# Mixing stage, sample frames: four heads in the four column parts of TensorE, block by block

## The edit

In `values(0)` and `values(1)` the loops over heads and key blocks change places, and head h writes PSUM partitions 32h to 32h+31, the h-th column part of TensorE, in place of partitions 0 to 31. `outputs(0)` does the same for the recurrent outputs, with first the four products of 32 rows and then the four of 128 rows. What reads these PSUM tiles follows: one VectorE copy of 32 partitions becomes four that shift rows, the four ScalarE sums of squares become one on 128 partitions, GpSimd works on one column, and the gate values of the sample arrive by four transfers, one per head, on shifted partitions.

```diff
--- before.py
+++ after.py
@@ -459,7 +459,10 @@
                 for z in ("v", "g"):
                     sp.dma_start(early[z][:, 0:2, :], scratch[z][0:OWN, :].rearrange("(t p) n -> p t n", p=P)
                                  ).then_inc(loaded["v"], 16)
-                    sp.dma_start(early[z][0:NEW, 2, :], scratch[z][OWN:C0, :]).then_inc(loaded["v"], 16)
+                sp.dma_start(early["v"][0:NEW, 2, :], scratch["v"][OWN:C0, :]).then_inc(loaded["v"], 16)
+                for h in range(H):
+                    sp.dma_start(early["g"][h * NEW:(h + 1) * NEW, 2, 0:P], scratch["g"][OWN:C0, h * P:(h + 1) * P]
+                                 ).then_inc(loaded["v"], 16)
         for i in range(NO):
             sp.wait_ge(stored[i], stored_count(max(k for k in range(NU) if k % NO == i)))
 
@@ -1286,6 +1289,7 @@
         return ap.rearrange("p h (b t) -> p h b t", t=2 * m)[:, :, :, m:2 * m]
 
     flat = lambda ap: ap.rearrange("p a b -> p (a b)")
+    quarter = lambda h: slice(h * NEW, (h + 1) * NEW)
     block = keep["block"]
 
     @block.sync
@@ -1308,11 +1312,11 @@
         nc.gpsimd.memset(mhalf[:, :], -0.5).then_inc(init, 1)
         pool.wait_ge(init, 5)
         for n, t in enumerate(OUT):
-            r = r_of(t)
+            w = 1 if n == 0 else H
             pool.wait_ge(so_ready, n + 1)
-            nc.gpsimd.tensor_scalar(rs[0:r, t, :], so[0:r, t, :], 1.0 / P, EPS, ALU.mult, ALU.add).then_inc(rsm_ready, 1)
+            nc.gpsimd.tensor_scalar(rs[:, t, 0:w], so[:, t, 0:w], 1.0 / P, EPS, ALU.mult, ALU.add).then_inc(rsm_ready, 1)
             pool.wait_ge(rsm_ready, n + 1)
-            nc.gpsimd.tensor_tensor(rs[0:r, t, :], rs[0:r, t, :], mhalf[0:r, :], ALU.pow).then_inc(rs_ready, 1)
+            nc.gpsimd.tensor_tensor(rs[:, t, 0:w], rs[:, t, 0:w], mhalf[:, 0:w], ALU.pow).then_inc(rs_ready, 1)
 
     @block.scalar
     def _(act):
@@ -1340,6 +1344,9 @@
             t = OUT[n]
             r = r_of(t)
             act.wait_ge(o_done, n + 1)
+            if n == 0:
+                nc.scalar.activation(on[:, 2, 0:P], psA[2][:, 0, :], ACT.Square, accum_out=so[:, 2, 0:1]).then_inc(so_ready, 1)
+                return
             for h in range(H):
                 last = nc.scalar.activation(on[0:r, t, h * P:(h + 1) * P], psA[t][0:r, h, :], ACT.Square,
                                             accum_out=so[0:r, t, h:h + 1])
@@ -1451,7 +1458,14 @@
             r = r_of(t)
             dve.wait_ge(rs_ready, n + 1)
             if n == 0:
-                dve.wait_ge(loaded["v"], 64)
+                dve.wait_ge(loaded["v"], 112)
+                for h in range(H):
+                    s = quarter(h)
+                    last = nc.vector.scalar_tensor_tensor(out=mixed[2][0:NEW, 2 * WH + h * P:2 * WH + (h + 1) * P],
+                                                          in0=psA[2][s, 0, :], scalar=rs[s, 2, 0:1], in1=g[s, 2, 0:P],
+                                                          op0=ALU.mult, op1=ALU.mult)
+                last.then_inc(mixed_c, 1)
+                return
             for h in range(H):
                 c = slice(h * P, (h + 1) * P)
                 last = nc.vector.scalar_tensor_tensor(out=mixed[t][0:r, 2 * WH + h * P:2 * WH + (h + 1) * P], in0=psA[t][0:r, h, :],
@@ -1489,8 +1503,10 @@
         for turn in range(2, NUNIT):
             if turn == 4:
                 dve.wait_ge(av_done, 2)
-                nc.vector.tensor_copy(mixed[2][0:NEW, 0:2 * WH].rearrange("p (a h d) -> p a h d", a=2, d=DH), psO[0:NEW, :, :, :]
-                                      ).then_inc(o_out, 1)
+                for h in range(H):
+                    dst = mixed[2][0:NEW, 0:2 * WH].rearrange("p (a h d) -> p a h d", a=2, d=DH)[:, :, h, :]
+                    last = nc.vector.tensor_copy(dst, psO[quarter(h), :, 0, :])
+                last.then_inc(o_out, 1)
             if turn == 3:
                 nc.vector.tensor_copy(whole[:, 0, :], tot[8][:, :, 0])
                 nc.vector.tensor_copy(whole[:, 1, :], tot[5][:, :, OWN >> 5])
@@ -1611,12 +1627,12 @@
                                             kvB[:, t + b, WH + h * DH:WH + (h + 1) * DH], start=b == 0, stop=b == 4)
             else:
                 cache, new = (cacheA, kvAs) if j == SA else (cacheB, kvBs)
-                for h in range(H):
-                    c = slice(WH + h * DH, WH + (h + 1) * DH)
-                    for b in range(5):
-                        r = P if b < 4 else NEW
+                for b in range(5):
+                    r = P if b < 4 else NEW
+                    for h in range(H):
+                        c = slice(WH + h * DH, WH + (h + 1) * DH)
                         vals = cache[:, b, c] if b < 4 else new[0:NEW, c]
-                        last = nc.tensor.matmul(psO[0:NEW, j, h, :], wT[j % 2][0:r, b, h * NEW:(h + 1) * NEW], vals,
+                        last = nc.tensor.matmul(psO[quarter(h), j, 0, :], wT[j % 2][0:r, b, quarter(h)], vals,
                                                 start=b == 0, stop=b == 4)
             last.then_inc(av_done, 1)
 
@@ -1626,19 +1642,27 @@
             r = r_of(t)
             if n == 0:
                 pe.wait_ge(taken_s, 6)
-                pe.wait_ge(loaded["v"], 64)
+                pe.wait_ge(loaded["v"], 112)
                 pe.wait_ge(loaded["s"], 16)
             elif n == 1:
                 pe.wait_ge(taken, LEVELS - 1)
                 pe.wait_ge(crossed, 1)
             else:
                 pe.wait_ge(qp_ready, LEVELS - 1)
+            if n == 0:
+                for h in range(H):
+                    nc.tensor.matmul(psA[2][quarter(h), 0, :], At[2][0:NEW, h, 0:NEW], v[0:NEW, 2, h * P:(h + 1) * P],
+                                     start=True, stop=False)
+                for h in range(H):
+                    last = nc.tensor.matmul(psA[2][quarter(h), 0, :], seg(qp, 2)[:, h, :], Ss[:, h, :], start=False, stop=True)
+                last.then_inc(o_done, 1)
+                return
             for h in range(H):
                 c = slice(h * P, (h + 1) * P)
                 nc.tensor.matmul(psA[t][0:r, h, :], At[t][0:r, h, 0:r], v[0:r, t, c], start=True, stop=False)
                 if t == 1:
                     nc.tensor.matmul(psA[t][:, h, :], Ax[:, h, :], v[:, 0, c], start=False, stop=False)
-                last = nc.tensor.matmul(psA[t][0:r, h, :], seg(qp, t)[:, h, :], (Ss if t == 2 else state0)[:, h, :],
+                last = nc.tensor.matmul(psA[t][0:r, h, :], seg(qp, t)[:, h, :], state0[:, h, :],
                                         start=False, stop=True)
             last.then_inc(o_done, 1)
 
```

## The program it belongs to

```python
# A: stick-breaking attention on 512 cached rows and 32 new ones
out_a = jnp.einsum('bhqk,bkhd->bqhd', w, v)          # q: 32 frames, k: 544 rows, d: 64
# B: softmax attention on 512 cached rows and 32 new ones
out_b = jnp.einsum('bhqk,bkhd->bqhd', p, v)          # same shapes
# C: gated linear recurrence, one block of 32 frames, state S of 128 x 128 per head
o = jnp.einsum('bhij,bjhv->bihv', A, v) + jnp.einsum('bihk,bhkv->bihv', q * jnp.exp(G), S)
oc = rmsnorm(o, onorm_c).reshape(B, T, W_C) * jax.nn.silu(gc)
mixed = jnp.concatenate([oa.reshape(B, T, W_A), ob.reshape(B, T, W_B), oc], axis=-1)
h = x + jnp.einsum('bte,ed->btd', mixed, w_o)        # then RMSNorm and a squared-ReLU MLP
```

## The kernel as it stood

| | |
|---|---|
| time before, median of 3 | 756.49 us (756.46 to 759.25) |
| the profiled execution's own time | 755.99 us |
| its span, slowest core (core 3) | 754.2 us |
| spans of the eight cores | 747.8 to 754.2 us |
| mean granted TensorE clock of the cores | 0.991 to 1.000 |
| busy over the span, TensorE matmul / VectorE / ScalarE / GpSimd | 96% / 55% / 44% / 14% |

### Profiler output for the unedited kernel

One profiled execution on the slowest core, in us unless ns is written; L12 is line 12 of the kernel. 1 busy time (PEld: TensorE's weight loads), 2 busy tenths in 40 slices (PEclk: granted clock), 3 DMA queues, 4 the chain that ended last, 5 costly groups with the idle time before them and its releaser, 6 DMA issues.

```text
span 754.2 us, 12945 instructions; the slowest of 8 cores (747.8 to 754.2 us)
## 1 busy us (share of the span) xinstructions
PE 727.5 (96%) x5136; PEld 653.4 (87%) x5136; DVE 417.8 (55%) x834; ACT 330.8 (44%) x629; POOL 104.9 (14%) x159
## 2 busy tenths in 40 slices
PE   6898989999899999999999999999999999999998
PEld 4776769888798887979889798788999999999998
DVE  4557564454827363635637367667567666654351
ACT  5734644333444343443335144445456556543321
POOL 0001121332212212213222212100100000000000
PEclk8999999999999999999999999999999999999999
DMA  8945821305030303012020036901355555456550
GB/s 247 328 170 169 253 83 62 130 15 196 1 109 4 112 1 94 20 48 66 1 84 1 2 119 186 346 8 55 115 180 185 174 196 190 168 184 200 197 188 15
DMA packets 34812, 92.44 MB, mean 123 GB/s; under 512 B 3296, under 2 KB 19552, under 8 KB 29760
## 3 DMA queue, kind: packets, MB, share of 16 engines
q1 hardware_dynamic: 29712, 85.18, 34.8%
q10 hardware_dynamic: 5040, 6.43, 2.4%
HBM read 83.59 MB, written 8.01 MB: 121 GB/s over the span
## 4 chain that ended last, share of the span: by engine, by line
PE 80%; DVE 2%; issue 2%; ACT 1%; POOL 0%; ACTq 0%; DVEq 0%; POOLq 0%
PE p_psP L293 24%; PE m_psZ L1927 13%; PE m_psW L1927 13%; PE p_psP L1104 11%; PE p_psO L1025 2%; PE p_psW L1013 2%; PE p_psZ L1001 2%; PE p_psS L977 2%; PE m_psA L1582 1%; PE m_psO L1610 1%; PE p_psT L962 1%; PE p_psK L989 1%; DVE p_wlo L736 1%; PE m_psZ L1539 1%; PE m_psW L1597 1%
## 5 line engine op out<-in xcount | busy, mean ns | idle before, releaser
L293 PE MATMUL p_psP<-p_whi,p_xhi 128*128 128x512 f32 x320 | 128.9, 403 | 1.1 <-DVE p_ob L819 1.1
L293 PE MATMUL p_psP<-p_whi,p_xlo 128*128 128x512 f32 x320 | 126.2, 394 | 0.0
L293 PE MATMUL p_psP<-p_wlo,p_xhi 128*128 128x512 f32 x320 | 125.8, 393 | 0.0
L92 ACT ACTIVATE r_whi<-r_wst 128x1024 fp32r<-128x1024 f32 x72 | 73.9, 1049 | 47.9 <-DMA r_wst<-in_w_ff 47.9
L1104 PE MATMUL p_psP<-p_xhi,p_whi 128*128 128x256 f32 (+1 forms) x288 | 86.1, 299 | 6.3 <-DVE p_ob L787 3.0
L99 DVE TENSOR_TENSOR r_wlo<-r_wst,r_whi 128x1024 fp32r<-128x1024 f32 x72 | 85.9, 1219 | 0.0
L1104 PE MATMUL p_psP<-p_xhi,p_wlo 128*128 128x256 f32 (+1 forms) x288 | 83.5, 290 | 0.0
L1104 PE MATMUL p_psP<-p_xlo,p_whi 128*128 128x256 f32 (+1 forms) x288 | 82.9, 288 | 0.0
L293 PEld LDWEIGHTS p_psP<-p_whi,p_xhi 128*128 128x128 f32 x320 | 60.2, 188 | 15.2 <-DVE p_ob L819 1.6
L293 PEld LDWEIGHTS p_psP<-p_whi,p_xlo 128*128 128x128 f32 x320 | 60.1, 188 | 14.1
L293 PEld LDWEIGHTS p_psP<-p_wlo,p_xhi 128*128 128x128 f32 x320 | 60.3, 189 | 12.7
(11 more groups left out here) (310 smaller groups left out, 1776.6 us busy)
## 6 DMA issues: line engine op xcount, KB each, us to landing
r_wst<-in_w_ff SPq DMA_DIRECT2D x36, 1024.0 KB, 4.9
p_wst<-in_w_in SPq DMA_DIRECT2D x32, 512.0 KB, 10.3
p_nat<-in_np SPq DMA_DIRECT2D x14, 512.0 KB, 3.7
p_xst<-in_xp SPq DMA_DIRECT2D x14, 512.0 KB, 6.0
e_bias<-in_bias SPq DMA_DIRECT2D x2, 1280.0 KB, 12.2
scratch_b<-p_ob ACTq DMA_DIRECT2D x6, 256.0 KB, 2.2
e_kvB<-scratch_b SPq DMA_DIRECT2D x1, 1536.0 KB, 8.1
p_xst<-in_x SPq DMA_DIRECT2D x4, 288.0 KB, 8.2
```

The costliest lines, as they stand in the source:

```text
L92: self.nc.scalar.activation(self.whi[z][:, e, :, :], self.wst[z][:, e, :, :], ACT.Copy).then_inc(self.whi_ready, 1)
L293: return nc.tensor.matmul(bank(n)[0:rows(units[n]), :], lhs, rhs, start=start, stop=stop)
```

## Timing with the edit

New time over old: 1.0032, so close to no change.

The changed kernel takes 760.91 us (median of 20 runs), the kernel before 758.17 us (20 runs beside it): ratio 1.0032, 95% interval 1.002 to 1.0044. It is slightly slower, where 752.8 us was forecast. The profiled execution took 756.71 us, its slowest core 754.9 us (core 4); it is the fastest of the twenty, so its trace shows the loss smaller than it mostly is.

The account below looks back on a forecast made before the run. TensorE's program order was taken to bound the mixing stage. Savings of 2.1 us (values of B) and 2.0 us (recurrent outputs) make 4.1, less 0.4 for gaps closing late leaves 3.7: 752.8 us, range 751.2 to 756.3.

Parts of the forecast that it names:

- The bound of the stage: Mixing stage: TensorE's program order was taken as the bound, the chain of waits running through it almost without a break.
- The price of a product in a column part: Attention B's cached values: about 20 ns per instruction, so 0.8 us in place of 3.05, which would save 2.25.
- The recurrent outputs: Sample's recurrent outputs on TensorE: some 0.7 us with one switch of row height in place of 2.7, saving 2.0.
- The limit by VectorE: Next recurrence level: waits for VectorE's take ending at 499.10, TensorE there at about 498.9, so 2.1 us of saving count.
- VectorE's copy: VectorE, in a gap before its next reduction: one copy of 0.68 us becomes four of about 0.28, 0.45 us more.
- the 0.4 us given back for gaps that close late: Whole kernel: 0.4 us taken off the summed saving of 4.1 us, which leaves 3.7.
- Time saved ahead of it becomes a wait: Attention A's values: off the chain, as TensorE waits for VectorE's normalisation ending at 493.26 us; no saving counted.
- The weight of the risk: Ahead of attention B's transposes: non-overlapping products and longer idle time costing TensorE granted clock; slower, chance 0.07.
- the time named for this case, 760.5 us: Slower ending: products don't overlap, idle time costs granted clock, VectorE's longer copy on the path; 760.5 us, chance 0.07.

## Afterwards

### Why the prediction was wrong

**Main cause.** The change makes TensorE finish attention A's values early, at a place where it then has to wait for VectorE. Its idle time ahead of attention B's transposes grows from 0.4 to 2.7 us, and behind that gap its granted clock falls from 1.00 (2.4 GHz) to 0.50 (1.2 GHz) while the mixing stage still has 35 us of unbroken TensorE work to do. With the values of A alone put back to head by head, the gap and the fall were gone and the kernel took 753.04 us against 756.78 before (ratio 0.993); with them left fast and the gap filled by redundant copies of the same products it took 752.58. With A cut to a fifth in the kernel before, and nothing else changed, a gap of 2.95 us alone made it 10 us slower (766.81 against 756.78).

**The bound of the stage: right.** The forecast took TensorE's order of work as the bound. With the clock kept up, the stage from B's scores to the join went from 44.86 to 40.56 us on all cores, which is what the two shortened groups give.

**The price of a product in a column part: right for B's values.** 20 ns for each instruction had been read from two groups that already alternated between column parts, which made 0.8 us for the values of B. Measured at full clock, with the values of A alone put back: 0.74 us against 3.05. The recurrent outputs were put at 0.7 us and took 0.71, against 2.67. That size has no working in the forecast: 16 instructions took 44 ns each, where 20 ns would have made 0.3 us, so that it came out so closely is in part luck. The Trainium skill, TensorE: Matmul & The Clock Gate, section "Why this matters for your kernels", says that products of few columns run at the same time when each writes its own 32 PSUM partitions; the trace agrees (76 ns for each instruction became 18.5).

**The limit by VectorE: misread, at a small price.** The forecast counted only 2.1 of the 2.25 us saved on B's values, because the next level of the recurrence would wait for VectorE's take of the level before it. It doesn't: with the values of A alone put back, that level starts at 500.12 us and VectorE's take ends at 500.35. In the program the level waits for the two multiplications ahead of the take, and only its last third for the sample's part of the take. 2.3 us were gained there. VectorE's copy grew from 0.68 to 1.17 us, as foreseen, and held nobody up. Of the 0.4 us given back for gaps that close late nothing was seen: the stage became 4.3 us shorter, and that kernel is 3.9 to 6.6 us faster than the kernel before by the interval of its ratio, where 3.7 was forecast.

**"Time saved ahead of it becomes a wait": the step that failed.** The values of A were rightly put off the critical path, and their saving was priced at zero. It was not zero: the longer wait itself costs. Ahead of the wait 2.3 us were saved that no one needed. Behind it, on the slowest core of the first profile, the level of the recurrence took 3.90 us instead of 2.14, the transposes 1.33 instead of 0.76 and the scores 1.17 instead of 0.64. The loss ate all of the 4.3 us on that core (stage 44.99 us, against 44.86 in the kernel before and 40.56 without the fall), and on the slowest core of another execution it was 7.8 us (48.4 against 40.56). Over the 16 cores of the two profiles of the changed kernel the clock stayed at half for 3.4 to 17 us, and each us of it made the stage about 0.45 us longer: some 9 to 10 us at half clock give back everything that the change saves.

**The weight of the risk: wrong.** The lower clock behind the longer idle time was named in the forecast as the way to a slower kernel, but tied there to the condition that the products wouldn't overlap, and given 0.07 together with it. The two are independent. It was the overlap that worked, in A, that made the idle time long. That the time named for this case, 760.5 us, lies close to the measured 760.91 is coincidence: it was to come from products that don't overlap and from VectorE's longer copy on the path, and neither happened. The trace of the kernel before already showed that such gaps are a likely risk and not a remote one: of the eight gaps of 2.0 to 4.0 us in TensorE's work on its eight cores between 20 and 480 us, five were followed by a fall of the granted clock to 0.50.

**The metric made it worse.** A forecast of one core's chain isn't one of the slowest of eight. How long the clock stays down differs from core to core: the stage took 42.1 us on the luckiest core of the changed kernel and 48.4 on the unluckiest, where all eight cores of the kernel before agree to 0.03 us. The average core came out even (753.1 and 753.5 us), the slowest 2.2 us later.

**What stays open.** Not shown is why the clock stayed down for so different a time on cores that run the same instructions, up to some 30 us on one core of the kernel with A cut, although TensorE was busy throughout. The Trainium skill, same page, section "What's actually happening", says that idle time puts the array's clock to half and sustained work brings it back; the traces agree with the first part on every core for the gaps of 2.7 us and more in the mixing stage, and with the second only with this spread. Nor is it shown where the limit of a harmless gap lies, or that there is a fixed one. The seven profiles, eight cores each, give bounds. A gap of 1.65 to 1.68 us at about 283 us and one of 1.3 us at about 198 us stand in all 56 traces and never lowered the clock. One of 1.7 to 2.15 us at about 111 us did so in 18 of 56. Those of 2.7 and 2.95 us in the mixing stage did so in all 24. Two cores of one execution of the kernel before, behind gaps of 2.13 and 2.09 us that end at 113.8 us, with the same work ahead and behind, show how open it is in between (granted clock 0.57 and 1.00, 20 and 32 matmuls in the same 4 us; core 1, then core 6):

```profile
114.00:118.00 4.00, 4.00 (x20) 0.57 0.00 0
114.00:118.00 4.00, 4.00 (x32) 1.00 0.19 65
```

### What to carry to other kernels

Before an engine is made faster at a place where it will then wait, work out how long TensorE will stand idle there, and which work comes behind the gap: at half clock it took nearly twice as long here (3.90 against 2.14 us), and the saving ahead of the gap is worth nothing. Look in the trace you have for gaps of that length elsewhere, and for what the granted clock did behind them. Leave a product that is off the chain of waits in its slow form, or put other work into the gap; here leaving it turned a kernel that was 0.3% slower into one that is 0.7% faster than the kernel before. On several cores ask for the spread as well as the mean, since the time is that of the slowest.

### What the hardware showed that was not expected

- Less work made a kernel slower by 10 us: four fifths of A's values left out, ratio 1.0125.
- Redundant matmuls were free and more: three superfluous copies of A's values, 2.5 us of work in a gap, and the kernel was about 0.9% faster than without them.
- One gap of 2.7 to 2.95 us in the mixing stage lowered the granted clock there on all eight cores in each of the three profiles that have it (two of the changed kernel, one with A cut), and it stayed at 1.00 in that stage in the four that don't (two of the kernel before, one with A head by head, one with A four times over). TensorE then worked without a pause and stayed at half clock for 3.4 us on one core and for some 30 on another.
- The busy share hides this: TensorE was busy for 96% of the span before and after, and at half clock it counts as fully busy. The granted clock by stretches shows it, and the same group's duration in its next turn (3.90 and 2.14 us).
